# Moving the low weight halves of twelve blocks from VectorE to GpSimd in a two-layer decoder step

### What does this kernel compute?

```python
proj = jnp.einsum('btd,de->bte', x, w_in)          # 24 column blocks of 128
# split into hq, hf, hi, hg, rq, rk, rv, rg, su
# HGRN2 (gated linear), retention and S5 heads, each with its state
mixed = jnp.concatenate([o_hg, o_rt, y5], axis=-1) @ w_out
x = _layer_norm(ALPHA * x + mixed, ln1_w, ln1_b)
ff = jnp.square(jax.nn.relu(x @ w_up)) @ w_down
x = _layer_norm(ALPHA * x + ff, ln2_w, ln2_b)
```

### What was edited?

The low halves of blocks 3, 5, 7, 9, 11, 13 of layer 0 and 4, 6, 8, 10, 12, 14 of layer 1 are made by GpSimd, with the same subtraction on the same tiles and a semaphore of their own. GpSimd's loop makes the low half of block k + 1 at step k. VectorE skips these blocks. TensorE and the loads wait on the semaphore of the engine that made the block.

```diff
+POOL_LOW = ((3, 5, 7, 9, 11, 13), (4, 6, 8, 10, 12, 14))
+LOW_BY_POOL = [POOL_LOW[_n // N_CHUNKS].count(_n % N_CHUNKS) for _n in range(DEPTH * N_CHUNKS)]
...
+        pool_low_ready = sem("pool_low_ready")
...
         def wait_low(eng, n):
 
-            eng.wait_ge(low_ready, n + 1)
+            if LOW_BY_POOL[n]:
+                eng.wait_ge(pool_low_ready, sum(LOW_BY_POOL[:n + 1]))
+            else:
+                eng.wait_ge(low_ready, n + 1 - sum(LOW_BY_POOL[:n + 1]))
...
+            def split_low(n):
+
+                if LOW_BY_POOL[n]:
+                    pool.wait_ge(high_ready, n + 1)
+                    pool.tensor_tensor(w_low[:, n % SPLIT_SLOTS, :], w_raw[:, n % RAW_SLOTS, :], w_high[:, n % SPLIT_SLOTS, :].bitcast(F32),
+                                       ALU.subtract).then_inc(pool_low_ready, 1)
...
                 for k in range(N_IN):
                     if k > 2:
                         pool.wait_ge(chunk_done, l * N_CHUNKS + k - 2)
+                    split_low(l * N_CHUNKS + k + 1)
...
             def split_low(n):
 
-                if n >= DEPTH * N_CHUNKS:
+                if n >= DEPTH * N_CHUNKS or LOW_BY_POOL[n]:
                     return
```

### Where does the old version spend its time?

One profiled execution on the slowest core, in us unless ns is written; L12 is line 12 of the kernel. 1 busy time (PEld: TensorE's weight loads), 2 busy tenths in 40 slices (PEclk: granted clock), 3 DMA queues, 4 the chain that ended last, 5 costly groups with the idle time before them and its releaser, 6 DMA issues. The chain is left out here.

```text
span 834.6 us, 18462 instructions
## 1 busy us (share of the span) xinstructions
PE 749.3 (90%) x7662; PEld 711.0 (85%) x7662; DVE 577.6 (69%) x1056; ACT 416.0 (50%) x760; POOL 36.0 (4%) x44
## 2 busy tenths in 40 slices
PE   4779678988999999989997989799899999999994
PEld 4669667788999999989986988587799999999993
DVE  7997995445778899885445789834577886666443
ACT  4726131444577755446345624444466874455323
POOL 4000010210000000000010002010000000000000
PEclk9989886998999999999996999899899999999998
DMA  8442111352435455444441333413144555555521
GB/s 330 150 143 85 53 53 50 114 203 74 141 123 179 167 177 192 159 145 142 173 152 51 102 104 105 143 51 110 55 173 139 184 172 187 178 177 178 179 99 53
DMA packets 30580, 113.61 MB, mean 136 GB/s; under 512 B 3521, under 2 KB 3729, under 8 KB 29985
## 3 DMA queue, kind: packets, MB, share of 16 engines
q1 hardware_dynamic: 27936, 101.83, 36.6%
q0 software_dynamic: 1984, 9.52, 3.0%
q10 hardware_dynamic: 576, 1.08, 0.3%
HBM read 108.24 MB, written 4.18 MB: 135 GB/s over the span
## 5 line engine op out<-in xcount | busy, mean ns | idle before, releaser
L1436 DVE TENSOR_TENSOR w_low<-w_raw,w_high 128x1024 fp32r<-128x1024 f32 x192 | 236.5, 1232 | 152.3 <-ACT w_high L1014 149.6
L1014 ACT ACTIVATE w_high<-w_raw 128x1024 fp32r<-128x1024 f32 x192 | 202.5, 1055 | 242.6 <-PE stream L963 231.5
L961 PE MATMUL stream<-a_high,w_high 128*128 128x264 f32 x768 | 237.9, 310 | 33.7 <-DVE a_low L1441 21.7
L962 PE MATMUL stream<-a_low,w_high 128*128 128x264 f32 x768 | 229.2, 298 | 0.0
L963 PE MATMUL stream<-a_high,w_low 128*128 128x264 f32 x768 | 228.4, 297 | 0.0
L961 PEld LDWEIGHTS stream<-a_high,w_high 128*128 128x128 f32 x768 | 155.8, 203 | 44.3 <-issue 22.4
L962 PEld LDWEIGHTS stream<-a_low,w_high 128*128 128x128 f32 x768 | 156.3, 204 | 0.3
L963 PEld LDWEIGHTS stream<-a_high,w_low 128*128 128x128 f32 x768 | 155.7, 203 | 0.0
L961 PE MATMUL stream<-h_high,w_high 128*128 128x264 f32 x512 | 148.6, 290 | 1.2 <-issue 0.5
L962 PE MATMUL stream<-h_low,w_high 128*128 128x264 f32 x512 | 145.1, 283 | 0.0
L963 PE MATMUL stream<-h_high,w_low 128*128 128x264 f32 x512 | 145.0, 283 | 0.0
(11 more groups left out here) (369 smaller groups left out, 953.7 us busy)
## 6 DMA issues: line engine op xcount, KB each, us to landing
w_raw<-in_weights SPq DMA_DIRECT2D x192, 512.0 KB, 3.3
mats<-in_matrices POOLq DMA_DIRECT2D x2, 1024.0 KB, 5.5
S_hg<-in_state_hg POOLq DMA_DIRECT2D x2, 768.0 KB, 5.0
out_hg_s<-S_hg POOLq DMA_DIRECT2D x2, 768.0 KB, 3.7
consts<-in_constants POOLq DMA_DIRECT2D x1, 1484.5 KB, 9.2
X<-in_xT ACTq DMA_DIRECT2D x4, 264.0 KB, 5.7
out_y<-X SPq DMA_DIRECT2D x1, 1056.0 KB, 3.9
S_rt<-in_state_rt POOLq DMA_DIRECT2D x2, 512.0 KB, 7.1
```

Of the source, the lines that this page charges most:

```text
L961: pe.matmul(bnk[:, 0:width], wh, xh, start=(first and kk == 0), stop=False)
L962: pe.matmul(bnk[:, 0:width], wh, xl, start=False, stop=False)
L1014: act.activation(w_high[:, n % SPLIT_SLOTS, :], w_raw[:, n % RAW_SLOTS, :], ACT.Copy).then_inc(high_ready, 1)
L1436: put(tt(w_low[:, n % SPLIT_SLOTS, :], w_raw[:, n % RAW_SLOTS, :], w_high[:, n % SPLIT_SLOTS, :].bitcast(F32), ALU.subtract), low_ready)
```

### How fast was the old version?

| | |
|---|---|
| median of three runs | 835.95 us (834.85 to 836.22) |
| profiled execution, its own time | 836.35 us |
| its span in the trace | 834.6 us |
| TensorE matmul busy | 749.3 us, 90% of the span |
| VectorE busy | 577.6 us, 69% |
| ScalarE busy | 416.0 us, 50% |
| GpSimd busy | 36.0 us, 4% |
| low halves (L1436), all 192 | 236.5 us on VectorE, 1232 ns each |
| high halves (L1014), all 192 | 202.5 us on ScalarE, 1055 ns each |

### Did it help?

New time over old: 1.0053, so slower.

The changed kernel took 843.63 us against 836.74 us, medians of 11 runs each. Two of the changed kernel's runs, both at 850.9 us, were disturbed and are left out of the ratio. The ratio of the others is 1.0053, with a 95% interval from 1.0029 to 1.0077, so the kernel became slower by about 4.4 us (0.0053 x 836.74). The means of these runs, 842.3 and 837.7 us, lie 4.6 us apart. Their medians lie further apart, 843.41 and 836.74 us: the runs of one kernel scatter over 10 us, those of the other over 6. The profiled execution took 839.71 us, with a span of 838.0 us.

A forecast was written before the change was run, and what follows sets the result against it. VectorE was taken to bound the mixer stretches: 13.5 us of delay from GpSimd's subtractions minus 10.3 us of removed work is about 3 us slower. Predicted 839.0 us, range 832 to 845.

The forecast's parts named there:

- VectorE sets the pace in the mixer stretches: Mixer part of both layers: VectorE is the bound, busy 9.65 of 10 us early in layer 0, 8.68 in layer 1.
- Nine subtractions, 10.3 us, lie on the path: Blocks 3, 5, 7, 9 of layer 0 and 6, 8, 10, 12, 14 of layer 1 save 9 x 1.14 us.
- Each moved subtraction gives back about 1.5 us, twice what a GpSimd select had cost VectorE: GpSimd's two-stream subtraction delays VectorE about twice a select's 0.77 to 0.88 us, less undisturbed parts: about 1.5 us.
- One price of 1.5 us for each counted block: All nine counted blocks of both layers were charged the same 1.5 us on VectorE, 13.5 us in sum.
- The saving of blocks 11 and 13 of layer 0 falls into slack: Layer 0, 60 to 70 us: TensorE itself is full, so VectorE's saving at these two blocks should gain nothing.
- The low halves reach TensorE in time: At moved blocks, GpSimd's low halves should not be late: three slots, and its queue is otherwise empty until the selects.
- The strongest way to a faster kernel, a hold no longer than a select's, at 833.2 us: Nine counted blocks: cost 9 x 0.83 = 7.5 us against 10.3 us saved, giving 833.2 us; chance of faster 0.31.

### Why the forecast of a slower kernel held, and which sizes were off

The main cause: while GpSimd's subtraction runs, a VectorE operation with both inputs in SBUF stands still until it is done. Nine of the twelve moved blocks met such an operation, or one on a single tile and a scalar (TENSOR_SCALAR, also on VectorE) that was held in the same way; eight of them held it for 2.1 to 2.2 us and one for 1.3 us, while each block gave back only about 1.13 us. With GpSimd's subtractions added and nothing taken from VectorE the kernel took 863.48 us against 837.3; with VectorE's twelve subtractions taken away and no GpSimd work it took 831.86 us. The change is both at once, and came out 0.53% slower (0.29% to 0.77%), about 4.4 us, where 3 us was forecast. The two parts do not simply add up (26.2 - 5.4 is 20.8 us). With all low halves left to VectorE, all twelve of GpSimd's subtractions held it, for 21.3 us, against nine and 18.7 us in the change. And with the subtractions only taken away, VectorE ran ahead into waits for the other engines, so that part of the saving was lost, while in the change the holds kept VectorE behind and it saved 13.4 us. In its trace 18.7 us lost and 13.4 us saved leave 5.3 us, near the 4.4 measured.

The Trainium skill, on the page SBUF — State Buffer, section SBUF: two separate sides, says that VectorE and GpSimd share a pair of ports under an exclusive lock, which a VectorE operation with two SBUF inputs needs against a GpSimd instruction that reads SBUF, and that whichever starts first keeps it for its whole instruction while the other is blocked. The traces agree: VectorE's subtraction at 48.84 us waited until GpSimd's ended at 51.16 us.

Point by point:

- **VectorE sets the pace in the mixer stretches.** Right. Taking the twelve subtractions away alone gave 5.4 us.
- **Nine subtractions, 10.3 us, lie on the path.** The size per subtraction was right: VectorE's queue moved up by 1.06 to 1.22 us for each that did not fall on idle time. The count was too small for the change itself, where all twelve together gave 13.4 us (6.9 in layer 0, 6.5 in layer 1). With the twelve only taken away it would have been too large: 5.4 us of 13.6 (12 x 1.13) reached the end. In the one trace of that kernel VectorE's queue was 6.41 us ahead of the kernel before at 66 us and 4.07 at 74 us, then 7.83 us ahead at 524 us and 1.7 us at 602 us; in that last stretch, from 532 to 557 us, TensorE's granted clock was 0.76, against 0.92 from 540 to 564 us before. That execution took 835.38 us, the longest of its ten.
- **Each moved subtraction gives back about 1.5 us, twice what a GpSimd select had cost VectorE.** The direction was right, the size was the term that was off. It scaled the 0.77 to 0.88 us by which a select had stretched one operation. But a hold lasts until GpSimd's instruction ends, so the measure is that instruction's own length: 2.36 to 2.39 us undisturbed, of which VectorE, already waiting or arriving shortly after, lost 2.1 to 2.2. The selects had cost less because a select is shorter. Where nothing disturbs it, it takes 1.08 us (timeline of GpSimd in the kernel before):

```profile
151.26 1.08 POOL L479 TENSOR_SCALAR_AFFINE_SELECT scratch<-late 8x1024 f32<-8x1024 f32 x1
```

  The forecast took 1.45 us for its undisturbed length, but both selects that it read, of 2.04 and 1.45 us, had begun while a two-input operation of VectorE was running. They ended at 515.64 and 520.75 us, and the VectorE subtractions beside them at 516.72 and 521.84, 1.08 and 1.09 us later: the same pattern as beside the moved subtractions. Summed, the twelve held VectorE for 18.7 us (12.24 in layer 0, 6.48 in layer 1), and the nine that were counted for 15.2 us, against the 13.5 us forecast. That nine blocks were held is luck: the forecast counted blocks 6 and 10 of layer 1, which held almost nothing, and left out 11 and 13 of layer 0, which held 3.48 us. That the sum came out near is in part luck too, as both of its terms were too small: 13.5 us of cost for 18.7, and 10.3 us of saving for 13.4.
- **One price of 1.5 us for each counted block.** This step missed. The price is 2.1 to 2.2 us or nothing, by what VectorE does at that moment. Blocks 4, 6 and 10 of layer 1 cost 0, 0.13 and 0 us, since VectorE sat idle or, but for the last 0.3 us at block 6, read one operand from PSUM. Therefore the loss is all in layer 0: with layer 0 alone changed the kernel took 842.47 us against 837.3, with layer 1 alone 837.48 us. That VectorE is not held with at most one SBUF input, outside its two-port modes, is also what the Trainium skill says on the page SBUF — State Buffer, section Who interferes with whom; the operations beside block 10 agree, at 0.42 and 0.87 us as before.
- **The saving of blocks 11 and 13 of layer 0 falls into slack.** Right where GpSimd got no work. In the trace of the kernel with the twelve subtractions taken away, VectorE was 4.69 us ahead before block 11 and 4.07 us ahead after block 13, at 74 us: it waited 2.07 us for a high half from ScalarE, while TensorE was busy 10.00 of 10 us (timeline of VectorE, then the window with PE, PEld, DVE, ACT, POOL busy, PEclk, DMA share, GB/s):

```profile
68.15 1.23 DVE L1449 TENSOR_TENSOR w_low<-w_raw,w_high 128x1024 fp32r<-128x1024 f32 x1 [2.07 <-ACT w_high L1027]
...
60.00:70.00 10.00, 10.00 (x181) 9.86 (x181) 6.80 (x12) 6.08 (x10) 0.00 (x0) 1.00 0.33 107
```

  In the change itself it did not hold. VectorE came later, and TensorE was busy 8.28 of 10 us from 60 to 70 us. VectorE's queue fell 1.22 us further behind over these two blocks, and its next wait for TensorE, 3.82 us before, was still 3.27, so only 0.55 us was absorbed.
- **The low halves reach TensorE in time.** Right. No TensorE wait in the trace of the changed kernel ends on GpSimd's subtraction, though that takes twice as long as VectorE's, 2.36 us against 1.23.
- **The strongest way to a faster kernel, a hold no longer than a select's, at 833.2 us.** It did not come about: eight of the nine holds were above 2 us, against 0.83 us. Nearest to it is layer 1, where half of the blocks held nothing, and there the change was even with the kernel before.

The difference between two single traces, 838.0 and 834.6 us, is smaller than what VectorE's queue lost, 5.37 us: VectorE's queue was 5.08 us behind at 130 us in layer 0, and only 1.37 us at 147 us, while TensorE's mean granted clock from 120 to 150 us was 0.83 against 0.72 before. With layer 1 alone changed the trace gained 4.5 us in that same stretch, where its work is that of the kernel before. So this gain is not the change's, and the verdict rests on many runs. What sets the clock from one execution to the next stays open.

### What carries over to other kernels?

Work that moves from a busy VectorE to an idle GpSimd is not removed from VectorE if its operations read two tiles in SBUF, or are scalar operations like those held here: each GpSimd instruction can stop VectorE for nearly its whole length, here about 2.15 of 2.4 us, to save 1.13. Compare GpSimd's length of the instruction with VectorE's, and move the work only to places where VectorE idles or reads PSUM; a share of free blocks (three of six in layer 1) only breaks even. Read such a hold as one operation that is longer by about the other engine's instruction, not as a general slowdown.

### What was unexpected of the hardware?

- A VectorE operation on three columns was held as long as a large one. Beside GpSimd's subtraction of block 3, which began at 20.18 us and took 2.36 us, two scalar operations on 128 x 3 elements took 2.54 us together where they had taken 0.37 us. In the timeline of VectorE of the kernel after:

```profile
20.04 0.16 DVE L2012 TENSOR_TENSOR low<-low 128x3 f32<-128x3 f32 x1
20.23 2.54 DVE L2014 TENSOR_SCALAR low<-low 128x3 f32<-128x3 f32 x2
22.80 1.23 DVE L1450 TENSOR_TENSOR w_low<-w_raw,w_high 128x1024 fp32r<-128x1024 f32 x1
```

- Operations with one tile as input can be held too: the scalar operation (TENSOR_SCALAR) that takes 0.69 us for 1024 columns, little more than half of the 1.23 us of a two-input one, took 2.89 us beside GpSimd.
- Adding GpSimd's work with nothing taken away cost 26 us, of which the holds on VectorE make up 21.3 us in the trace, though it is on an engine that was busy for 4% of the time before.
